# Expert slots in the fused stage, placed by TensorE's work: 76 in place of 68, and two rounds fewer in the expert stage

**Trace summary.** The page is one execution under the profiler, slowest core; times in us unless marked ns, Lnnn a source line. Parts: engine busy times, 40 slices in busy tenths (PEclk is TensorE's granted clock), DMA queues, the critical chain, the costliest instruction groups (busy, mean ns, idle before and its releaser), DMA issues.

```text
span 3949.9 us, 34618 instructions
## 1 busy us (share of the span) xinstructions
PE 3041.5 (77%) x11614; PEld 1664.6 (42%) x11614; DVE 2118.7 (54%) x3304; ACT 883.0 (22%) x2189; POOL 1260.6 (32%) x1120
## 2 busy tenths in 40 slices
PE   4697667788999877498877777777777777777776
PEld 2676556545565566455332322232323232322221
DVE  1114230677765654564655555566666665555543
ACT  1012111212443410211322222222222232222212
POOL 0100000334443232143444334334444433434442
PEclk8898878989999988799999999999999999999998
DMA  9899779799998798698999999999999999999997
GB/s 388 285 341 325 243 254 370 284 385 367 328 354 307 275 335 319 241 355 334 391 422 422 422 422 422 422 422 422 422 422 422 422 422 421 422 422 422 422 422 314
DMA packets 406787, 1462.56 MB, mean 370 GB/s; under 512 B 43753, under 2 KB 231025, under 8 KB 266385
## 3 DMA queue, kind: packets, MB, share of 16 engines
q0 software_dynamic: 151312, 1092.12, 67.1%
q1 hardware_dynamic: 229130, 354.70, 25.5%
q10 hardware_dynamic: 26224, 14.18, 1.2%
HBM read 1427.19 MB, written 38.52 MB: 371 GB/s over the span
## 4 chain that ended last, share of the span: by engine, by line
issue 25%; POOL 14%; DMA 13%; DVE 1%; ACT 0%; POOLq 0%; PE 0%; SPq 0%; DVEq 0%; ACTq 0%; PEldq 0%
DMA slots_u<-in_expert_u_dram,experts 11%; POOL slots_u L2171 6%; POOL exp_v_more L2172 4%; POOL slots_v L2172 3%; DMA slots_u<-in_expert_u_dram,exp_experts_s 1%; DVE slots_u L1052 0%; DMA exp_gain_s<-mods_d 0%; DVE exp_y L2193 0%; POOLq L2167 0%; DVE exp_y L2194 0%; PE exp_acc L2369 0%; ACT exp_acc L2271 0%; ACT exp_y L2270 0%; ACT L2273 0%; DVE exp_onehot L1883 0%
## 5 line engine op out<-in xcount | busy, mean ns | idle before, releaser
L2321 PE MATMUL exp_acc<-slots_v,exp_diag 128*128 128x512 f32 x1600 | 754.7, 617 | 256.9 <-ACT exp_diag L2261 245.0
L2321 PE MATMUL exp_acc<-exp_v_more,exp_diag 128*128 128x512 f32 x1568 | 749.3, 628 | 220.6 <-ACT exp_diag L2261 220.0
L1052 DVE CUSTOM_DVE_ANT_0 slots_u<-slots_u,exp_h_odd 128x2048 f32<-128x2048 f32 x256 | 586.8, 2292 | 536.8 <-DMA slots_u<-in_expert_u_dram,experts 534.2
L2171 POOL DMA_INDIRECT slots_u<-in_expert_u_dram,experts x392 | 384.6, 981 | 1048.6 <-DVE slots_dots L1052 960.5
L1052 DVE CUSTOM_DVE_ANT_0 slots_u<-slots_u,slots_h 128x2048 f32<-128x2048 f32 x256 | 584.6, 2289 | 245.9 <-DMA slots_u<-in_expert_u_dram,experts 206.9
L2321 PEld LDWEIGHTS exp_acc<-slots_v,exp_diag 128*128 128x128 f32 x1600 | 296.1, 194 | 715.5 <-ACT exp_diag L2261 400.8
L2321 PEld LDWEIGHTS exp_acc<-exp_v_more,exp_diag 128*128 128x128 f32 x1568 | 298.7, 198 | 669.7 <-issue 454.3
L1597 PE MATMUL front_low<-front_hT,front_w 128*128 128x384 f32 x1408 | 494.7, 502 | 34.0 <-DMA front_w<-in_w_in_dram 22.6
L1058 ACT ACTIVATE slots_gelu<-slots_dots 128x1 f32<-128x1 f32 x520 | 105.5, 203 | 1630.9 <-DVE slots_dots L1052 1622.4
L1039 POOL DMA_INDIRECT slots_u<-in_expert_u_dram,experts x120 | 224.7, 1873 | 671.7 <-DVE hT L1072 652.7
L1072 DVE SCALAR_TENSOR_TENSOR hT<-slots_v,slots_weight,hT 128x2048 f32<-128x2048 f32 x116 | 272.0, 2344 | 203.3 <-ACT slots_weight L1065 202.3
(11 more groups left out here) (382 smaller groups left out, 2344.0 us busy)
## 6 DMA issues: line engine op xcount, KB each, us to landing
w<-in_w_in_dram SPq DMA_DIRECT2D x22, 2048.0 KB, 11.2
front_w<-in_w_in_dram SPq DMA_DIRECT2D x44, 1024.0 KB, 16.3
ada_ada_w<-in_w_ada_dram SPq DMA_DIRECT2D x16, 2048.0 KB, 23.2
first_ada_w<-in_w_ada_dram SPq DMA_DIRECT2D x16, 2048.0 KB, 14.6
out_w<-in_w_out_dram SPq DMA_DIRECT2D x16, 2048.0 KB, 21.1
route_w<-in_w_q_dram SPq DMA_DIRECT2D x16, 2048.0 KB, 18.7
out_ada_w<-in_w_ada_dram SPq DMA_DIRECT2D x8, 2048.0 KB, 19.7
route_ada_w<-in_w_ada_dram SPq DMA_DIRECT2D x8, 2048.0 KB, 17.9
```

The source lines that it names most:

```text
L1052: self.nc.vector.tensor_tensor_reduce(u, u, h2, 1.0, 0.0, ALU.mult, ALU.add, self.dots[:, e:e + 1])\
L2171: pool.indirect_dma_start(slots.u[:, j], None, slots.U, at).then_inc(slots.u_in[j], 16)
L2321: last = nc.tensor.matmul(acc[:, c * N:(c + 1) * N], lhsT, rows[:, c * N:(c + 1) * N], **flags)
```

**Old kernel.**

| What | Value |
| --- | --- |
| time, median of 3 | 3943.64 us (3943.22 to 3957.79) |
| the profiled execution: its time, its span | 3951.8 us, 3949.9 us |
| busy TensorE, VectorE, ScalarE, GpSimd | 77%, 54%, 22%, 32% |
| first and last matmul of the fused stage's projection (L1597) | 722.2 us, 1350.3 us |
| first and last matmul of the output stage (L1816) | 1406.8 us, 1612.3 us |
| first and last diagonal matrix of the expert stage (L2261) | 1883.9 us, 3874.1 us |
| VectorE, one dot of a slot (L1052) | 2289 ns |
| VectorE, one addition of a slot (L1072) | 2344 ns |
| moved in 2000 to 2100 us (expert stage) | 422 GB/s |

**Computes.**

```python
def peer(h, w_q, sub_keys, expert_u, expert_v):
    ...
    qr = (xt @ w_q).reshape(n, PEER_HEADS, 2, PEER_DKEY // 2).astype(jnp.float32)
    sc = jnp.einsum('nhpc,pkc->nhpk', qr, sub_keys.astype(jnp.float32))
    s1, i1 = lax.top_k(sc[:, :, 0], PEER_TOPK)
    s2, i2 = lax.top_k(sc[:, :, 1], PEER_TOPK)
    ...
    top_s, pos = lax.top_k(cand, PEER_TOPK)
    eidx = jnp.take_along_axis(cidx, pos, axis=-1)
    gate = jax.nn.softmax(top_s, axis=-1)
    ...
        ub = expert_u[eb].astype(jnp.float32)
        a = jax.nn.gelu(jnp.einsum('td,thkd->thk', xb.astype(jnp.float32), ub))
        vb = expert_v[eb].astype(jnp.float32)
        return jnp.einsum('thk,thkd->td', gb * a, vb)
```

**Change tried.** The number of tile 0's slots in the fused stage goes from 68 to 76. So the expert stage begins at round 31 of tile 0's 32 in place of round 29; the output and routing stages keep six rounds each. The slots are no longer spread evenly over the 44 steps: a step's share goes by 3 plus its number of attention units. That is 3 for steps 0 to 19, 36 and 37, 4 for steps 20 to 35, 5 for steps 38 to 43, 160 in all. A step can then have three slots, and ScalarE and VectorE get the instructions for the third.

```diff
@@ -1082,7 +1084,7 @@
-FRONT_SLOTS = 68
+FRONT_SLOTS = 76
 OUT_ROUNDS, ROUTE_ROUNDS = 6, 6
@@ -1120,7 +1122,9 @@
     WEIGHTS_AT = 4
-    slots_at = lambda s: range(FRONT_SLOTS * s // STEPS, FRONT_SLOTS * (s + 1) // STEPS) if s < STEPS else ()
+
+    due = list(itertools.accumulate((3 + len(at) for at in at_step[0:STEPS]), initial=0))
+    slots_at = lambda s: range(FRONT_SLOTS * due[s] // due[-1], FRONT_SLOTS * due[s + 1] // due[-1]) if s < STEPS else ()
     w_view = w_in[0].rearrange("(k p) n -> p k n", p=P)
@@ -1382,8 +1386,8 @@
                 if s >= 2 and B.kind(s - 2) == "g":
                     root(head_of(s - 2))
-                if len(own) > 1:
-                    slots.weigh(act, own[1] // R, own[1] % R)
+                for n in own[1:]:
+                    slots.weigh(act, n // R, n % R)
                 if s % 4 == 3 and s // 4 + 1 < PH:
@@ -1483,6 +1487,9 @@
                 if len(own) > 1:
                     slots.add(dve, own[0] // R, own[0] % R)
+                if len(own) > 2:
+                    slots.dot(dve, own[2] // R, own[2] % R, slots.h2[:])
+                    slots.add(dve, own[1] // R, own[1] % R)
                 if s == STEPS:
                     slots.add(dve, (FRONT_SLOTS - 1) // R, (FRONT_SLOTS - 1) % R)
```

More of the change, by code:

```diff
@@ L1 @@
 from contextlib import ExitStack
+import itertools
 import numpy as np
```

**Forecast.** The prediction took gathers to pace the expert stage, and transfers early and in the middle, then VectorE late, to bound the fused stage: 3943.6 - 22.5 (expert stage) + 14 (fused stage) = 3935 us, range 3917 to 3953.

**After the run.** The kernel now needs 0.52% less time.

The changed kernel takes 3929.44 us (median of 20 runs, 3921.45 to 3944.64). The kernel before, timed beside it, takes 3950.50 us (3937.21 to 3966.58). The ratio is 0.9948, 95% interval 0.9937 to 0.9960, so the change makes the kernel about 20.5 us faster, a step of 0.5%. Single runs of one kernel are spread over some 20 to 30 us, so one profiled execution gives a stretch only to a few microseconds.

What follows compares the result with a forecast made beforehand.

Steps and rivals of the forecast that it cites:

- The expert stage: Expert stage, eight slots fewer: worth 40 us by pace, but tile 1's first gather waits for its picks; gives back 22.5 us.
- The first 20 steps: Fused stage, early, queues full and TensorE waiting for weights: some 2.4 slots fewer give back about 10 us.
- Steps 20 to 35: Fused stage, 16 middle steps: 5.7 slots more want 28 us of transfers, room for some 20; about 10 us lost.
- Step 36 to the end: Fused stage, last steps: five slots more put 23 us on busy VectorE ahead of attention units; another 14 us lost.
- a change within 0.5%: Whole kernel: time within 0.5% of before, chance 0.70; faster by over 0.5% had 0.23, slower 0.07.
- The slow way: Fused stage: crowded steps stall TensorE, its clock falls as early, the stage takes 40 us more, giving 3961 us.

**Why the kernel got faster, and where the prediction was right and wrong.**

**The main cause is the placement of the slots in the fused stage, not their number.** With the new placement and the old 68 slots the kernel took 0.9959 of the time before (interval 0.9941 to 0.9976), about 16 us less. With 76 slots spread evenly it took 0.9995 (0.9983 to 1.0008), no difference. Both parts together gave 0.9948 (0.9937 to 0.9960), about 20.5 us. What the eight extra slots give on top of the placement is a few microseconds and within the two intervals.

The time of the fused stage is read in three stretches of its 44 steps: steps 0 to 19 without attention, steps 20 to 35 with one attention unit each, and from step 36 to the stage's end. The new placement alone takes five slots out of the first stretch, where the transfers set the pace, and lays two of them into the second, where TensorE does, and three into the third. The fused stage of that kernel was 25 us shorter, with the expert stage as long as before.

The profiled executions show what this does. Each row is a kernel with the slots that stood in each of the three stretches, and what the stretch took, in us:

| kernel | steps 0-19: slots, us | steps 20-35 | step 36 to end | expert stage | ratio |
| --- | --- | --- | --- | --- | --- |
| before (68, even) | 30, 259.0 | 25, 232.6 | 13, 172.9 | 2080.9 | 1 |
| 68, new placement | 25, 234.5 | 27, 224.8 | 16, 180.3 | 2081.4 | 0.9959 |
| 76, new placement (the change) | 28, 240.6 | 30, 226.4 | 18, 191.0 | 2055.6 | 0.9948 |
| 76, even | 34, 271.6 | 28, 226.5 | 14, 181.8 | 2055.6 | 0.9995 |
| 68 even, eight more early | 38, 288.1 | 25, 234.0 | 13, 177.4 | 2055.6 | 1.0045 |
| 68 even, eight more late | 30, 261.6 | 25, 226.9 | 21, 205.1 | 2056.0 | 1.0010 |

Stretches with the same number of slots differ by up to 7 us from kernel to kernel (25 in the middle: 226.9, 232.6, 234.0), so a single difference of a few microseconds says nothing.

- A slot in the first 20 steps costs about 4.1 us ((288.1 - 234.5) / 13). That is a mean: from 25 to 28 slots the stretch grew by 6 us, from 28 to 30 by some 20, from 30 to 38 by some 28.
- A slot in the last stretch costs about 3.7 us (205.1 less 175.2, the mean of the two with 13, over 8). This too is a mean: from 13 to 16 slots the stretch grew by 5 us, from 16 to 21 by 25.
- A slot in steps 20 to 35 costs nothing that shows: 25 slots took 227 to 234 us, 30 took 226.
- A slot taken from the end of tile 0 in the expert stage gives back about 3.2 us (25.3 / 8), less than it costs at either end of the fused stage.

With the new placement held, the eight more slots made the fused stage 18.4 us longer (639.6 to 658.0) and output and routing stages 3.3, and the expert stage 25.8 shorter: 4 us in all. At these prices more slots in the fused stage pay where they go to the middle, or where others are moved to the middle with them. More than 30 slots in the middle were not tried.

**The expert stage: -22.5 us forecast, -25.3 measured.** The step held. The prediction took the 5.0 us between two dots there, and subtracted that the first gather must now wait for tile 1's first choice of experts. It had tile 1's first dot 22.5 us earlier; counted from the stage's start it came 23.7 us earlier (at 39.0 us in place of 62.7). All four complete kernels that start the expert stage at round 31 agree: 2055.6 to 2056.0 us, against 2080.9 and 2081.4 from round 29. Eight slots at 5.0 us are 40 us; some 15 us of it go to GpSimd's wait of 29.2 us until the choice is made.

**The first 20 steps: -10 us forecast, -18.4 measured.** The mechanism was right, its size was not. The prediction named TensorE's waits for weights and its clock, but counted only the transfers of two to three slots. Two slots fewer took away 14.6 us of waits for weights (22.6 to 8.0), and TensorE's busy time for about as many matmuls fell by 3.7 us (225.6 to 221.9). Where the queues are full, the weights come late, TensorE idles, and part of its matmuls run at the 1.2 GHz level in place of 2.4: one of the projection's took 486 ns in the median and up to 1007 ns. In the window from 790 to 860 us the mean granted clock was 0.85 before, and 0.93 after the change. TensorE's waits for weights in the stretch were these in the two kernels (waits: us in total, times, longest):

```profile
PE front_low L1597 <- DMA front_w<-in_w_in_dram: 22.6, 4, 6.6
```

```profile
PE front_low L1604 <- DMA front_w<-in_w_in_dram: 8.0, 3, 4.5
```

They follow the slots in the stretch, roughly: 10.1 us with 25 slots, 8.0 with 28, 16.7 and 22.6 with 30, 28.9 with 34, 38.4 with 38, and none at all when 30 slots stood there but their v rows were not gathered. That last kernel did the 20 steps in 229 us in place of 262 with the same work on VectorE, so the transfers of the slots are shown to be the cause. With the additions taken from VectorE instead (64 us of its work) the stretch lost only 7 us.

The Trainium skill has a rule that bears on it, in "DMA: Bandwidth & Descriptors", section "Queues, rings and completion order": each DMA engine serves the queues that have work in turn, packet by packet. By that rule a weight load gets only its turns beside the gathers of another queue, and the waits above are in line with it (38.4 us with 38 slots, 8.0 with 28).

**Steps 20 to 35: +10 us forecast, -6.2 measured.** This step failed: no loss came. The prediction took the DMA share of 0.89 as the occupied part of a fixed capacity, so that 28 us of new transfers met only some 20 us of room. (It also counted 5.7 slots more and 216 us; the program lays 30 slots there in place of 25, and the stretch had taken 232.6 us.) But the rate rose: the stretch moved 385 GB/s after the change against 337 before, and TensorE was busy 220 of 226 us, so little was left to lose. In a kernel with half of the slots' transfers taken away this stretch still took 220 us, with 235 GB/s. The bound here is TensorE, and up to 30 slots hide behind it. The fall by 6.2 us itself is not explained: with the old 25 slots there and eight more late, the stretch took 226.9 us too.

**Step 36 to the end: +14 us forecast, +18.1 measured.** The sign held, and the reason held in part. The slots do stand ahead of the attention units on VectorE: in the last stretch TensorE's waits for VectorE's masked scores rose from 2.0 to 9.9 us.

```profile
PE front_low L1526 <- DVE front_scores L1430: 2.0, 3, 0.8
```

```profile
PE front_low L1533 <- DVE front_scores L1434: 9.9, 4, 4.9
```

But no row stood behind the 14 us (VectorE was to get 23 us more work, and nothing tells why 14 of them would show), and two things are missing from it. The first is the clock. Of the 18.1 us, 13 stand in the eight steps: 7.5 us of them are idle time of TensorE and 5.5 more busy time for as many matmuls, at a mean granted clock of 0.92 in place of 0.96. The other 5 us stand behind the last step, where the last attention units ran at a mean clock of 0.59 in place of 0.81. This last part is not to be put down to the late slots alone: with the old 13 slots there and eight more early, these units ran at 0.58 too, and the stretch took 177.4 us.

The second is the transfers, in which the prediction saw room (a share of 0.68). With eight more slots late the stretch took 205.1 us; without the additions on VectorE (in the whole fused stage) 190.0, without the v gathers 190.2. So each of the two takes 15 us off. By the waits, the transfers work through the operands of attention: TensorE's wait ahead of the first unit of step 38 was 7.4 us before and 19.6 with eight slots late, 5.1 of it were left without the v gathers and 11.5 without the additions. The loads of these operands landed 4.4 to 6.4 us after their issue in the kernel before, and 6.1 to 18.9 us with eight slots late. The waits for masked scores did not move without the v gathers (14.5 and 14.8 us) and fell to 8.5 without the additions. That the v rows hold up the additions, and these the attention units behind them, is therefore not what these traces show.

**Output and routing stages: nothing forecast, +4.3 us.** Their work was not changed. The four kernels with other placements or counts gave 483.5, 489.9, 480.3 and 480.4 us for the two stages where the kernel before gave 482.5, so this term is within what single executions differ by.

**The sum.** Forecast 3935 us, or 8.6 us less than before; measured 3929.4 us in a range of 3917 to 3953, and 20.5 us less by the ratio. The direction was right and the range held, but the forecast was less than half of the effect. It gave 0.70 to a change within 0.5%; the measured 0.52%, with an interval of 0.40 to 0.63%, lies on that border. That 3935 came within 6 us of the measured time is luck in part: it started from 3943.6 us, the median of three executions, where twenty gave 3950.5, and from there its own steps lead to 3942 us, which is 13 us too long and still in the range. The fused stage was to grow by 14 us and in fact shrank by 6.5; two steps were at fault, the middle stretch (16 us off) and the size of the waits in the early one (8 us off). The late one was 4 us longer than forecast, output and routing stages 4 us longer, the expert stage 3 us shorter. These differences take the forecast of -8.5 to the profiled execution's -27.5 us; the median of many runs has -20.5. The slow way that the prediction named, crowded steps that stall TensorE until its clock falls, showed in the last stretch only, and did not cost 40 us.

**What to carry to other kernels.**

When background work is laid under a stage, cut the stage where its bound changes and price one unit of the work in each stretch; here it cost 4.1, 0 and 3.7 us in stretches next to each other, and where the units stood mattered more than how many there were. The place that was free here was the one where TensorE was the bound: its busy time was nearly the stretch's length (224 of 233 us before, at a clock of 0.97), though the transfers already showed a share of 0.92. The prices are means over several slots, and those of the outer stretches are uneven, so time the counts between. Before filling a stage further, compare the price with what the unit gives back where it comes from, less the wait that its leaving exposes.

**What the runs showed of the hardware.**

- A DMA share near 0.9 was not near the end of capacity, and 1.00 was not its end. In steps 20 to 35 the share of 0.92 went with 337 GB/s and 1.02 with 385 GB/s, and in the changed kernel the 70 us from 1140 us ran at 410 GB/s with a share of 1.04. In the expert stage the whole stretch from 1900 to 3900 us ran at 422 GB/s before the change and 421 after. The Trainium skill, in "DMA: Bandwidth & Descriptors", section "Where 436 GB/s comes from", puts the ceiling of the path into the core's memory at 435 GB/s, and says that between HBM and that memory a limit of about 358 GB/s per core binds, half of what it gives for the stack that two cores share. The trace, with one core at work, is at 97% of the first and 64 GB/s above the second, so here the first is the one to reckon with.
- In the first 20 steps the mean rate stayed at 372 to 393 GB/s in every kernel with 28 slots or more and all their rows gathered, and more slots only made the stretch longer. The expert stage, where nearly all bytes are gathers, ran at 422 GB/s. Single windows of the mix of weights, gathers and stores went higher (406 GB/s from 790 to 860 us after the change), so the mean is no hard limit of the mix; what keeps it below 422 is not shown.
- Weights that come late cost TensorE twice, by the wait and by the clock behind it. When the v rows were no longer gathered, in the kernel with the eight slots late, TensorE's waits for weights in the first 20 steps went from 16.7 us to none, the mean granted clock went from 0.94 to 0.99, and TensorE's busy time for about as many matmuls from 226 to 218 us; the stretch got 33 us shorter.
